# Differential-attention heads: the rotary swap by DMA moves in place of a permutation product

## The chip, the cores and the metric

One NeuronCore of one Trainium2 chip runs the whole program. The metric is device microseconds of one execution, lower is better, as the median of several runs.

## The reference

Two blocks follow one another on 512 tokens of width 1024: a hybrid mixer with a convolutional feed-forward part, and a second block of two layers, the second of which is differential attention. Only that layer bears on the change. It has 8 heads, each with two sub-heads of 64 channels, 512 tokens of queries and 512 + 256 keys and values (the 256 come from a context and are not rotated):

```
q, k, v, gate = project(h, True)          # q and k are rotated: apply_rope(q, cos, sin)
q_c, k_c, v_c, gate_c = project(h_c, False)
o1, o1_c = prefix_attention(q[:, :, :, 0:1], k[:, :, :, 0], v, ...)
o2, o2_c = prefix_attention(q[:, :, :, 1:2], k[:, :, :, 1], v, ...)
return combine(o1, o2, gate)              # o1 - lambda * o2, norm, gate
```

The rotation turns the two halves (32 channels each) of every 64-channel sub-head against each other: out = x * cos + swapped(x) * sin, where the swapped x has its halves exchanged and the part that comes from the second half has its sign turned.

## The kernel before, in words

All matrices are held with channels on the 128 partitions and tokens along the free dimension. Products of float32 are made of three matmuls on values split into a high and a low part. Weights come in blocks of 1 MB on SP's queue into one of two halves of `raw` (function `weights`, L543, which waits until the block before in that half is split); GpSimd splits each block in four pieces into `w_hi` (L648) and `w_lo` (L639), waiting first for the block that TensorE is done with.

In the differential layer TensorE's order is written out by hand (L1448 to L1466). Iteration h of eight projects head h + 1 in 32 chunks (`diff_chunk`, 8 each for query, key, gate and value) and lays the work of head h between them: eight score units (`diff_scores`, before chunks 0, 3, 6, ... 21), turning the value (`diff_turn_v`), four turns of the mixed probabilities (`diff_turn`, L1433, before chunks 8, 14, 20, 28) and four value products (`diff_values`, L1445, before chunks 10, 16, 22, 30). The rotation of the next head's query and key, `diff_rotate`, stands before chunk 19, the fourth chunk of the gate. It multiplies `dq` and `dk` (128x512 float32) by the permutation matrix `sq_c[:, 3, :]` into the PSUM pair `X_PAIR`, at L1400 and L1401. Head 0 is projected ahead of the loop, with its rotation at the same place.

ScalarE copies the projected query to `dq` (L1983), the key to `dk` (L1987, 128x768), the value and the gate out of PSUM, takes the exponentials (L2019) and makes high parts of the rotated query and key (L2007 to L2014) for the scores.

VectorE's order in an iteration (L2799 to L2827) is: `top`, the maximum of a score unit (L2772), eight times; `mix`, the weighted difference of two exponentials (L2781), four times; `copy_turn`, the copy of half a turned tile (L2787), and `out`, four times each. Between `top(h, 6)` and `copy_turn(h, 2)` stands `read_rotated(h + 1)`: two multiplications of the rotated values in PSUM by the sine (L2753 to `dtq`, L2754 to `dtk`). After `copy_turn(h, 2)` comes `rope_sum`: two multiplications by the cosine in SBUF (L2757, L2758) and two additions (L2760, L2761). `low_parts` (L2765 to L2768) ends the preparation; the first scores of the next head wait for it.

The value chunks of TensorE wait for `rot_read`, since they write the same PSUM pair. SP's part of the stage is one call, `weights(STREAM["diff"] + 2, STREAM["diff_out"])` (L617), followed by two loads of `ada_w`.

Of the kernel before, what the change touches and what calls it, by code (L numbers as in the profile page):

```python
# [19 lines left out]
ALU = mybir.AluOpType  # L20
# [3 lines left out]
P = 128  # L24
T = 512
# [12 lines left out]
B_HEADS, B_D = 8, 64  # L38
# [12 lines left out]
STREAM = {}  # L51
# [63 lines left out]
def build(nc, x_t, ctx_t, stream, ada_w, vectors, squares, level_masks, scan_mask, ropes, lora_w, gate_w,  # L115
# [22 lines left out]
    sq_c = fixed("sq_c", [P, 8, P])  # L138
# [24 lines left out]
    sq = reg("sq", [P, KT, T], 16)  # L163
# [327 lines left out]


    q_full = Later(lora_in, 2)
    rot_full = Later(lora_full, 12)
    gate_full = Later(lora_evac, 12)
    vt_full = Later(chunk_end, 1)
    q_evac = Later(exps_in, 2)
# [1 line left out]
    gate_evac = Later(kk_raw, 4)  # L499
    v_evac = Later(kk_sq, 4)  # L500
    vt_evac = Later(kk_sum, 4)
    rot_read = Later(kk_max, 4)
    roped = Later(kk_root, 4)
    qk_high = Later(bonus_in, 4)
    qk_low = Later(bonus_sum, 4)
# [31 lines left out]
    def _(sp):  # L537
# [76 lines left out]
        ada_block(17, 13)  # L614
        ada_block(18, 14)
        ada_block(19, 15)
        weights(STREAM["diff"] + 2, STREAM["diff_out"])  # L617
        for b in (20, 21):
            sp.wait_ge(split_full, STREAM["diff_out"] + b - 21)
            ada_block(b, b - 4)  # L620
# [98 lines left out]
    def _(pe):  # L719
# [648 lines left out]
        def diff_chunk(h, part, k):  # L1368

            A, B = half_of(DIFF_A[h]), half_of(DIFF_A[h] + 1)  # L1370
            w, tile, wide_out = {"q": (A, k, False), "k": (A, KT + k, True), "gate": (B, k, False), "v": (B, KT + k, True)}[part]
            if k == 0:
                if part == "q":
                    pe.wait_ge(split_full, DIFF_A[h] + 1)
                    if h:
                        pe.wait_ge(*gate_evac.at(h))
                elif part == "k":
                    pe.wait_ge(*(vt_evac.at(h) if h else x_centred.at(KT)))
                elif part == "gate":
                    pe.wait_ge(split_full, DIFF_A[h] + 2)  # L1380
                    pe.wait_ge(*q_evac.at(h + 1))
                elif part == "v":
                    pe.wait_ge(*rot_read.at(h + 1))
            if h == 0 and part == "q":
                pe.wait_ge(mh_ready, KT + k + 1)
            hi, lo = w_hi[:, w, tile, :], w_lo[:, w, tile, :]
            own = key_pair(h) if part == "k" else X_PAIR
            spans = ((pairs[own][:, 0, :], 0, T), (pairs[own][:, 1, 0:C], T, TA)) if wide_out else ((banks[G_BANK][:, :], 0, T),)
            for out, a, b in spans:
                pe.matmul(out, hi, h2_hi[:, k, a:b], start=(k == 0), stop=False)  # L1390
                pe.matmul(out, hi, h2_lo[:, k, a:b], start=False, stop=False)  # L1391
            for out, a, b in spans:
                mm = pe.matmul(out, lo, h2_hi[:, k, a:b], start=False, stop=(k == KT - 1))  # L1393
            if k == KT - 1:
                mm.then_inc({"q": q_full.sem, "k": block_done, "gate": gate_full.sem, "v": block_done}[part], 1)

        def diff_rotate(h):
            pe.wait_ge(*q_evac.at(h + 1))
            pe.wait_ge(*k_evac.at(h + 1))
            pe.matmul(pairs[X_PAIR][:, 0, :], sq_c[:, 3, :], dq[:, :], start=True, stop=True)  # L1400
            pe.matmul(pairs[X_PAIR][:, 1, :], sq_c[:, 3, :], dk[:, 0:T], start=True, stop=True).then_inc(rot_full.sem, 1)  # L1401

        def diff_turn_v(h):
            pe.wait_ge(*v_evac.at(h + 1))
# [43 lines left out]
        PARTS = [(part, k) for part in ("q", "k", "gate", "v") for k in range(KT)]  # L1448
        TURN_AT, VALUES_AT = (8, 14, 20, 28), (10, 16, 22, 30)
        for c, (part, k) in enumerate([(part, k) for k in range(KT) for part in ("q", "k")] + PARTS[2 * KT:]):  # L1450
            if c == 19:
                diff_rotate(0)
            diff_chunk(0, part, k)
        for h in range(B_HEADS - 1):
            for c, (part, k) in enumerate(PARTS):
                if c % 3 == 0 and c < 24:
                    diff_scores(h, c // 3)
                if c == 2:
                    diff_turn_v(h)
                if c == 19:  # L1460
                    diff_rotate(h + 1)
                if c in TURN_AT:
                    diff_turn(h, TURN_AT.index(c))
                if c in VALUES_AT:
                    diff_values(h, VALUES_AT.index(c))
                diff_chunk(h + 1, part, k)  # L1466
# [661 lines left out]
    def _(dve):  # L2128
# [620 lines left out]
        low_rows, high_rows = slice(0, 64), slice(64, 128)  # L2749

        def read_rotated(h):
            dve.wait_ge(*rot_full.at(h + 1))
            dve.tensor_tensor(dtq[:, :], pairs[X_PAIR][:, 0, :], rope[:, 1, :], ALU.mult)  # L2753
            dve.tensor_tensor(dtk[:, :], pairs[X_PAIR][:, 1, :], rope[:, 1, :], ALU.mult).then_inc(rot_read.sem, 1)  # L2754

        def rope_sum(h):
            dve.tensor_tensor(dq[:, :], dq[:, :], rope[:, 0, :], ALU.mult)  # L2757
            chain.link(dve.tensor_tensor(dk[:, 0:T], dk[:, 0:T], rope[:, 0, :], ALU.mult))  # L2758
            dve.wait_ge(*rot_read.at(h + 1))
            dve.tensor_tensor(dq[:, :], dq[:, :], dtq[:, :], ALU.add)  # L2760
            dve.tensor_tensor(dk[:, 0:T], dk[:, 0:T], dtk[:, :], ALU.add).then_inc(roped.sem, 1)  # L2761

# [296 lines left out]
def constants():  # L3059

    j, t = np.meshgrid(np.arange(P), np.arange(P), indexing="ij")
    same = (j // CHUNK) == (t // CHUNK)
    sq = np.zeros((P, 9, P), np.float32)
    sq[:, 8] = (np.arange(P)[:, None] % 32 // 16 == np.arange(P)[None, :] // 64) / 16.0
    sq[:, 0] = j == t
    sq[:, 1] = 1
    sq[:, 2] = same
    sq[:, 4] = same & (j < t)
    sq[:, 5] = same & (j <= t)

    def rotation(rows, half):

        r = np.zeros((P, P), np.float32)
        for start in rows:
            for i in range(half):
                r[start + half + i, start + i] = -1
                r[start + i, start + half + i] = 1
        return r
    sq[:, 3] = rotation([0, 64], 32)
    lv = np.zeros((P, 12, P), np.float32)  # L3080
    for n in range(6):
        s = 1 << n
        low = (j // (2 * s) == t // (2 * s)) & (j % (2 * s) >= s) & (t % (2 * s) < s)
        lv[:, n] = low
        lv[:, 6 + n] = low.T
    scan = np.ones((P, T), np.float32)
    scan[:, ::CHUNK] = 0

    def angles(dim):
        n = dim // 4  # L3090
        inv = (np.float32(10000.0) ** (-np.arange(n, dtype=np.float32) / np.float32(n))).astype(np.float32)
        row, c = np.repeat(np.arange(T // 64, dtype=np.float32), 64), np.tile(np.arange(64, dtype=np.float32), T // 64)
        return np.concatenate([row[:, None] * inv, c[:, None] * inv], axis=-1).T
    ropes = np.zeros((2, P, 2, T), np.float32)
    a = angles(32)
    for o in (32, 48, 64, 80):
        ropes[0, o:o + 16, 0] = np.cos(a)
    for o in (0, 96):
        ropes[0, o:o + 16, 1], ropes[0, o + 16:o + 32, 1] = -np.sin(a), np.sin(a)
    b = angles(64)  # L3100
    for o in range(0, P, 32):
        ropes[1, o:o + 32, 0], ropes[1, o:o + 32, 1] = np.cos(b), np.sin(b)
    return {"squares": sq, "level_masks": lv, "scan_mask": scan, "ropes": ropes}


# [15 lines left out]
```

## Time and profile before

| what | value |
|---|---|
| median of 3 runs | 1777.9 us |
| lowest and highest run | 1777.76 and 1782.23 us |
| span of the profiled execution | 1776.4 us (its own time is not listed apart) |
| TensorE busy | 1697.5 us, 96% of the span |
| VectorE, ScalarE, GpSimd busy | 57%, 43%, 54% of the span |
| chain that ended last, by engine | PE 51%, issue 19%, POOL 16%, DVE 9%, ACT 3% |
| rotation matmuls (L1400 and L1401) | 16 instructions each |

The span is the time from the first to the last instruction of one profiled execution; a run's time holds what lies around it too. In the profile PE is TensorE, DVE is VectorE, ACT is ScalarE, POOL is GpSimd and SPq the issues of SyncE's DMA queue. Busy times of matmuls overlap, since they are pipelined. Times in a timeline are microseconds from the start of the span; L and a number is a line of the kernel.

### The profile page before, as it was taken

How to read it: one execution, taken by the hardware profiler on the slowest of the kernel's cores; microseconds unless marked ns; L12 is line 12 of the kernel's file. 1: busy time of each engine (PE TensorE's matmuls, PEld its weight loads, DVE VectorE, ACT ScalarE, POOL GpSimd, SP SyncE). 2: the span in 40 equal slices, each digit the busy share in tenths (PEclk: the TensorE clock that was granted, in tenths of full speed). 3: DMA queues.
4: the chain of work that ended last, by engine and by line, in shares of the span. 5: the costliest groups of instructions: out<-in, count | busy, mean ns of one | idle time of the engine just before them, and what ended most of it. 6: DMA issues, size and time to landing. Idle time of an engine off the chain costs nothing.

```text
span 1776.4 us, 26816 instructions
## 1 busy us (share of the span) xinstructions
PE 1697.5 (96%) x10602; PEld 1393.1 (78%) x10602; DVE 1014.9 (57%) x1276; ACT 763.0 (43%) x1261; POOL 954.4 (54%) x758
## 2 busy tenths in 40 slices
PE   8999999989799999999998999999989999999987
PEld 7677999867488888888787777776877888888765
DVE  4697544575655555201455666667485666666575
ACT  4553767422333333101433565567134444444572
POOL 4443777767099999999356022224554444444062
PEclk9999999989899999999999999999999999999998
DMA  5221000233022222424112000001331111111211
GB/s 191 72 95 48 2 1 2 97 145 157 33 75 101 102 100 94 166 101 170 50 48 72 25 24 1 25 0 57 110 155 48 48 47 44 45 45 46 88 68 48
DMA packets 18870, 126.38 MB, mean 71 GB/s; under 512 B 2096, under 2 KB 2352, under 8 KB 4304
## 3 DMA queue, kind: packets, MB, share of 16 engines
q1 hardware_dynamic: 18624, 124.41, 19.1%
q8 instruction: 75, 1.23, 0.3%
q10 hardware_dynamic: 144, 0.52, 0.1%
q14 instruction: 27, 0.22, 0.0%
HBM read 122.83 MB, written 2.10 MB: 70 GB/s over the span
## 4 chain that ended last, share of the span: by engine, by line
PE 51%; issue 19%; POOL 16%; DVE 9%; ACT 3%; DMA 0%; POOLq 0%; ACTq 0%; DVEq 0%; SPq 0%
POOL w_hi L648 8%; PE banks L1233 5%; POOL cacc L670 4%; PE banks L1212 4%; POOL w_lo L639 3%; PE banks L1390 3%; PE banks L1393 3%; PE banks L1391 3%; PE banks L1095 3%; PE banks L1100 3%; PE banks L1096 3%; PE banks L751 2%; PE banks L1445 2%; PE banks L752 2%; PE banks L753 2%
## 5 line engine op out<-in xcount | busy, mean ns | idle before, releaser
L648 POOL TENSOR_TENSOR w_hi<-raw,der 128x512 fp32r<-128x512 f32 x296 | 341.0, 1162 | 455.8 <-PE banks L1393 184.9
L639 POOL TENSOR_TENSOR w_lo<-raw,w_hi 128x512 fp32r<-128x512 f32 x336 | 468.9, 1408 | 65.9 <-ACT w_hi L1536 65.9
L751 PE MATMUL banks<-h_hi,w_hi 128*128 128x512 f32 x496 | 198.7, 401 | 5.6 <-DVE h_lo L2368 5.3
L752 PE MATMUL banks<-h_lo,w_hi 128*128 128x512 f32 x496 | 194.4, 392 | 0.0
L753 PE MATMUL banks<-h_hi,w_lo 128*128 128x512 f32 x496 | 194.2, 392 | 0.0
L1390 PE MATMUL banks<-h_hi,w_hi 128*128 128x512 f32 (+1 forms) x384 | 146.8, 382 | 0.1
L1391 PE MATMUL banks<-h_lo,w_hi 128*128 128x512 f32 (+1 forms) x384 | 131.5, 358 | 0.0
L2019 ACT ACTIVATE dP<-banks,der 128x768 f32<-128x768 f32 x64 | 57.7, 902 | 159.9 <-DVE der L2772 159.9
L751 PEld LDWEIGHTS banks<-h_hi,w_hi 128*128 128x128 f32 x496 | 93.6, 189 | 35.1 <-issue 12.7
L1393 PE MATMUL banks<-h_hi,w_lo 128*128 128x512 f32 (+1 forms) x384 | 116.5, 358 | 0.0
L698 POOL TENSOR_TENSOR Of<-Of,Ls 128x768 f32<-128x768 f32 x8 | 14.7, 1833 | 186.7 <-DVE Ls L2574 186.7
L752 PEld LDWEIGHTS banks<-h_lo,w_hi 128*128 128x128 f32 x496 | 93.8, 189 | 19.8 <-issue 1.4
L753 PEld LDWEIGHTS banks<-h_hi,w_lo 128*128 128x128 f32 x496 | 93.8, 189 | 19.5
L2772 DVE TENSOR_REDUCE der<-banks 128x1 f32<-128x768 f32 x64 | 60.8, 953 | 70.0 <-PE banks L1426 69.9
L1233 PE MATMUL banks<-Pf,V 128*128 128x512 f32 x192 | 99.2, 598 | 0.3 <-issue 0.3
L1095 PE MATMUL banks<-h_hi,w_hi 128*128 128x512 f32 (+1 forms) x256 | 92.6, 362 | 4.6 <-DVE h_lo L2471 1.8
L2563 DVE TENSOR_REDUCE nmr<-banks 128x1 fp32r<-128x768 f32 x64 | 60.5, 945 | 59.7 <-PE banks L1183 58.9
L670 POOL TENSOR_TENSOR cacc<-glu_s,cacc 128x512 f32<-128x512 f32 x48 | 60.3, 1278 | 63.7 <-ACT glu_s L1634 63.7
L1872 ACT ACTIVATE Pf<-banks 128x512 f32<-128x512 f32 x112 | 66.6, 595 | 62.8 <-PE banks L1212 60.8
L1096 PE MATMUL banks<-h_lo,w_hi 128*128 128x512 f32 (+1 forms) x256 | 86.1, 353 | 0.0
L1390 PEld LDWEIGHTS banks<-h_hi,w_hi 128*128 128x128 f32 x384 | 72.8, 190 | 16.4 <-issue 1.9
L1391 PEld LDWEIGHTS banks<-h_lo,w_hi 128*128 128x128 f32 x384 | 73.1, 190 | 10.3 <-issue 1.9
(491 smaller groups left out, 4152.5 us busy)
## 6 DMA issues: line engine op xcount, KB each, us to landing
raw<-in_stream SPq DMA_DIRECT2D x84, 1024.0 KB, 4.8
ada_raw<-in_ada_w SPq DMA_DIRECT2D x18, 1024.0 KB, 6.9
raw<-in_ada_w SPq DMA_DIRECT2D x4, 1024.0 KB, 4.8
xT<-in_x_t SPq DMA_DIRECT2D x2, 1024.0 KB, 6.1
xT<-in_x_t SPq DMA_DIRECT2D x1, 2048.0 KB, 7.9
ada_end<-in_ada_w SPq DMA_DIRECT2D x2, 1024.0 KB, 5.8
out_t<-z SPq DMA_DIRECT2D x8, 256.0 KB, 2.1
ctxT<-in_ctx_t SPq DMA_DIRECT2D x1, 1024.0 KB, 6.8
```

The lines of the kernel that those rows point to most:

```text
L639: return pool.tensor_tensor(lo[:, h, part(i), :], raw_tiles(half)[:, part(i), :], hi[:, h, part(i), :], ALU.subtract)
L648: pool.tensor_tensor(hi[:, h, part(i), :], raw_tiles(half)[:, part(i), :], one, ALU.mult).then_inc(hi_done, 1)
L670: pool.tensor_tensor(cacc[:, j, :], tap_out[i % 4], cacc[:, j, :], ALU.add).then_inc(conv_done, 1)
L751: pe.matmul(banks[b][:, :], hi, tile(rhs_hi, k), start=(at_k == 0), stop=False)
L752: pe.matmul(banks[b][:, :], hi, tile(rhs_lo, k), start=False, stop=False)
L753: mm = pe.matmul(banks[b][:, :], lo, tile(rhs_hi, k), start=False, stop=(at_k == KT - 1))
L1095: pe.matmul(out, hi, cols(rhs_hi, k0 + k, a, b), start=(k == 0), stop=False)
L1096: pe.matmul(out, hi, cols(rhs_lo, k0 + k, a, b), start=False, stop=False)
L1233: mm = pe.matmul(pairs[1][:, 0, :], v[:, j, :], Pf[:, i % 4, :], start=(j == 0), stop=(j == 5), skip_group_check=True)
L1390: pe.matmul(out, hi, h2_hi[:, k, a:b], start=(k == 0), stop=False)
L1391: pe.matmul(out, hi, h2_lo[:, k, a:b], start=False, stop=False)
L1393: mm = pe.matmul(out, lo, h2_hi[:, k, a:b], start=False, stop=(k == KT - 1))
```

## The change

The permutation product is taken out. In its place SP issues eight DMA moves a head: for the query and for the key, each of the four groups of 32 partitions is moved from `dq` or `dk` to its swapped place in `dtq` or `dtk`. The moves wait for ScalarE's copy of the query and of the key, and count on the semaphore `s_const`. VectorE waits for all eight of a head, multiplies `dtq` and `dtk` in place by the sine table, whose sign is now turned in the first half of each 64 rows, and goes on as before. The value chunks of TensorE wait for the copy of the key instead of `rot_read`. SP's load of weights is cut in pieces, so that the moves of head h stand behind the loads of head h + 1 and ahead of those of head h + 2.

```diff
-        weights(STREAM["diff"] + 2, STREAM["diff_out"])
+        def swap_halves(h):
+            for src, dst, done in ((dq, dtq, q_evac), (dk, dtk, k_evac)):
+                sp.wait_ge(*done.at(h + 1))
+                for r in range(0, P, 64):
+                    sp.dma_start(dst[r:r + 32, :], src[r + 32:r + 64, 0:T]).then_inc(half_moved.sem, 16)
+                    sp.dma_start(dst[r + 32:r + 64, :], src[r:r + 32, 0:T]).then_inc(half_moved.sem, 16)
+
+        first = STREAM["diff"] + 2
+        for h in range(B_HEADS):
+            weights(first, DIFF_A[h] + 4 if h < B_HEADS - 1 else STREAM["diff_out"])
+            first = DIFF_A[h] + 4
+            swap_halves(h)
...
-                    pe.wait_ge(*rot_read.at(h + 1))
+                    pe.wait_ge(*k_evac.at(h + 1))
...
-        def diff_rotate(h):
-            pe.wait_ge(*q_evac.at(h + 1))
-            pe.wait_ge(*k_evac.at(h + 1))
-            pe.matmul(pairs[X_PAIR][:, 0, :], sq_c[:, 3, :], dq[:, :], start=True, stop=True)
-            pe.matmul(pairs[X_PAIR][:, 1, :], sq_c[:, 3, :], dk[:, 0:T], start=True, stop=True).then_inc(rot_full.sem, 1)
...
-            if c == 19:
-                diff_rotate(0)
...
-                if c == 19:
-                    diff_rotate(h + 1)
...
         def read_rotated(h):
-            dve.wait_ge(*rot_full.at(h + 1))
-            dve.tensor_tensor(dtq[:, :], pairs[X_PAIR][:, 0, :], rope[:, 1, :], ALU.mult)
-            dve.tensor_tensor(dtk[:, :], pairs[X_PAIR][:, 1, :], rope[:, 1, :], ALU.mult).then_inc(rot_read.sem, 1)
+            dve.wait_ge(*half_moved.at(16 * HALF_MOVES * (h + 1)))
+            chain.mark(dve.tensor_tensor(dtq[:, :], dtq[:, :], rope[:, 1, :], ALU.mult))
+            chain.mark(dve.tensor_tensor(dtk[:, :], dtk[:, :], rope[:, 1, :], ALU.mult))
...
-            dve.wait_ge(*rot_read.at(h + 1))
...
-        ropes[1, o:o + 32, 0], ropes[1, o:o + 32, 1] = np.cos(b), np.sin(b)
+        ropes[1, o:o + 32, 0], ropes[1, o:o + 32, 1] = np.cos(b), np.sin(b) if o % 64 else -np.sin(b)
```

## Rows read from the trace of the kernel before

**Rows 1.** Windows, seven iterations: stretch, busy us (count) of each engine, clock, DMA.

```profile
core 0: us, PE busy (x) PEld busy (x) DVE busy (x) ACT busy (x) POOL busy (x), PEclk, DMA share, GB/s
1361.18:1675.30 314.12, 313.14 (x1806) 265.58 (x1807) 191.46 (x269) 132.24 (x273) 126.94 (x103) 0.99 0.12 44
```

**Rows 2.** One source line, TensorE: durations in ns, first and last start in us.

```profile
L1400 PE MATMUL banks<-dq,sq_c x16: 591/592/592, 1344.8 to 1657.5; 128*128 128x512 f32 x16
```

**Rows 3.** The chain that ended last, the rotation in iteration 0: start, length, what.

```profile
1388.87 0.86 PE banks L1400 x2
1389.73 0.86 PE banks L1401 x2
```

**Rows 4.** One source line, ScalarE: the copy of the key.

```profile
L1987 ACT ACTIVATE dk<-banks x8: 802/803/813, 1342.9 to 1654.0; 128x768 f32<-128x768 f32 x8
```

**Rows 5.** Timeline of iteration 0 around the rotation: start, length in us, engine, line.

```profile
1385.62 0.80 ACT L1987 ACTIVATE dk<-banks 128x768 f32<-128x768 f32 x1
...
1389.12 0.94 DVE L2772 TENSOR_REDUCE der<-banks 128x1 f32<-128x768 f32 x1
...
1389.80 1.27 POOL L639 TENSOR_TENSOR w_lo<-raw,w_hi 128x512 fp32r<-128x512 f32 x1
...
1391.03 1.04 POOL L648 TENSOR_TENSOR w_hi<-raw,der 128x512 fp32r<-128x512 f32 x1
...
1391.83 0.55 DVE L2787 COPY dPT<-banks 128x384 f32<-128x384 f32 x1
...
1392.03 2.98 POOL L639 TENSOR_TENSOR w_lo<-raw,w_hi 128x512 fp32r<-128x512 f32 x2
...
1392.30 1.58 DVE L2757 TENSOR_TENSOR dq<-dq,rope 128x512 f32<-128x512 f32 x1
...
1393.86 1.50 PE L1445 MATMUL banks<-dV,dPT 128*128 128x128 f32 x12
```

**Rows 6.** Timeline of SP's queue: the load issued when GpSimd's split of head 1 ended.

```profile
1353.29 0.33 SPq L547 DMA_DIRECT2D raw<-in_stream  x1
```

**Rows 7.** DMA issues by line: count, KB each, median us from issue to landing.

```profile
raw<-in_stream SPq DMA_DIRECT2D x84, 1024.0 KB, 4.8
...
out_t<-z SPq DMA_DIRECT2D x8, 256.0 KB, 2.1
...
spread<-in_squares SPq DMA_DIRECT2D x1, 64.0 KB, 2.8
```

**Rows 8.** Two source lines, VectorE: by the sine and by the cosine (min/median/max ns).

```profile
L2753 DVE TENSOR_TENSOR dtq<-banks,rope x8: 691/693/694, 1346.7 to 1659.0; 128x512 f32<-128x512 f32 x8
...
L2757 DVE TENSOR_TENSOR dq<-dq,rope x8: 681/1576/1582, 1347.9 to 1660.6; 128x512 f32<-128x512 f32 x8
```

**Rows 9.** Timeline of iteration 0, from the seventh maximum on.

```profile
1396.80 0.95 DVE L2772 TENSOR_REDUCE der<-banks 128x1 f32<-128x768 f32 x1
...
1399.26 1.02 DVE L2781 SCALAR_TENSOR_TENSOR Pd<-dP,der,dP 128x768 f32<-128x768 f32 x1
...
1400.80 0.82 PE L1433 MATMUL banks<-sq_c,Pd 128*128 128x128 f32 x6
...
1404.53 0.96 DVE L2768 TENSOR_TENSOR KL<-dk,KK 64x768 fp32r<-64x768 f32 x1
...
1406.98 0.40 PE L1425 MATMUL banks<-KK,QQ 128*128 128x512 f32 x1
```

**Rows 10.** Timeline of head 0: last addition, low parts, GpSimd's next split, first scores.

```profile
1352.04 1.78 DVE L2761 TENSOR_TENSOR dk<-dk,dtk 128x512 f32<-128x512 f32 x1
...
1356.86 0.69 DVE L2765 TENSOR_TENSOR QQ<-dq,QQ 64x512 fp32r<-64x512 f32 x1 [3.05 <-ACT KK L2010]
...
1358.58 1.53 POOL L648 TENSOR_TENSOR w_hi<-raw,der 128x512 fp32r<-128x512 f32 x1 [5.32 <-PE banks L1393]
...
1359.22 1.70 DVE L2768 TENSOR_TENSOR KL<-dk,KK 64x768 fp32r<-64x768 f32 x1
...
1361.18 0.47 PE L1425 MATMUL banks<-KK,QQ 128*128 128x512 f32 x1 [2.69 <-DVE KL L2768]
```

**Rows 11.** Timeline of the last projected head: TensorE's third product with the values.

```profile
1662.19 1.50 PE L1445 MATMUL banks<-dV,dPT 128*128 128x128 f32 x12
```

More of the change, by code:

```diff
@@ L493, in build @@
     q_full = Later(lora_in, 2)
-    rot_full = Later(lora_full, 12)
     gate_full = Later(lora_evac, 12)
@@ L501, in build @@
     vt_evac = Later(kk_sum, 4)
-    rot_read = Later(kk_max, 4)
+    half_moved = Later(s_const, 96)
+    HALF_MOVES = 8
     roped = Later(kk_root, 4)
@@ L3069, in constants @@
     sq[:, 5] = same & (j <= t)
[L3071 to L3079, printed above, removed]
     lv = np.zeros((P, 12, P), np.float32)
```

## The prediction

> **What bounds the kernel now.** I read the span first, then the windows of the differential-attention stage, then the timeline of one head on all engines, then single source lines, then the DMA issues. In the stretch in which the seven repeated iterations run, TensorE is busy for 313.14 of 314.12 us [rows 1]: there it is TensorE's order of work that sets the end, and any microsecond taken out of it counts until another engine is late. VectorE is busy 191 us and GpSimd 127 us in the same stretch, so neither is the bound on average; what matters is when each has its piece ready. Numbers of an iteration are those in which head 0 is scored and head 1 projected. From the first rotation to the last there are (1657.5 - 1344.8) / 7 = 44.7 us an iteration [rows 2], and six of them run the same way with GpSimd at work beside them, so one is worked out for all; the rotation of head 0 and that of head 7 (at 1657 us) stand apart.
>
> **What is removed from TensorE.** The rotation is two float32 products, each of two instructions: sixteen on a line for eight heads [rows 2]. Busy times of matmuls overlap, so I take the chain that ended last, which counts each stretch once: 0.86 us for the query's product and 0.86 for the key's, one behind the other, 1.72 us [rows 3]. That is at most 8 x 1.72 = 13.8 us.
>
> **What is added on the DMA queue.** Eight moves of 64 KB a head. The four of the query can be issued when the query is copied, a dozen microseconds before the key, while SP has nothing else to issue; they are hidden. The four of the key wait for its copy, which takes 0.80 us and in the iteration shown ends at 1385.62 + 0.80 = 1386.42 [rows 4, 5]. Behind that wait stands SP's load of the second next weight block, which cannot go before GpSimd's split ends at 1392.03 + 2.98 = 1395.01 [rows 5], so the wait costs the weights nothing. In the last head the wait also holds two loads of ada_w; their first reader comes after the values of head 7 are projected, at 1675.30 [rows 1], about 20 us after the key is copied, against 1.6 us of issues and a few of transfer: nothing. An issue occupies SP for 0.33 us [rows 6]; I take 0.4 from issue to issue, so the last one goes 1.2 us behind the first. No transfer from SBUF to SBUF stands in the trace. The nearest rows to landing are 2.1 us (256 KB out), 2.8 us (64 KB in) and 4.8 us (1024 KB in) [rows 7]. I take 2.8, the row of the same size, and keep 2.1 and 4.8. The key has landed 0.1 + 1.2 + 2.8 = 4.1 us after its copy, at 1390.5. The Trainium skill (DMA: Bandwidth & Descriptors, Anatomy of one DMA) gives about 2.0 us fixed plus bytes over 436 GB/s; by it the key lands 0.6 us earlier, an estimate from that page, and the sum stays the same but for head 7, which gains up to 0.6 us more.
>
> **What changes on VectorE, and this decides.** The two multiplications by the sine read PSUM now and take 0.69 us in all eight heads [rows 8]. After the change both of their inputs are in SBUF. The multiplication by the cosine is that very form (two SBUF inputs, 128x512) and takes 0.68 us at its least and 1.58 us at its median [rows 8]. The timeline shows why: the one at 1392.30 ends at 1393.88, 0.6 us after GpSimd's piece that began at 1392.03 would end by the 1.27 us of its like, and GpSimd's next piece is late in turn: two pieces take 2.98 us in place of 2.5 [rows 5]. So the two engines take turns, instruction by instruction, and each VectorE instruction waits out the piece that is running. GpSimd splits a block in pieces without a gap until 1395.0, and was at it before 1389.80, just across the moved multiplications.
>
> **An iteration, worked through.** VectorE is free for the sine at 1389.12 + 0.94 = 1390.06 [rows 5]. Landing at 1390.5 does not matter, as GpSimd's piece from 1389.80 holds it off until 1391.05 [rows 5]. First multiplication to 1391.65 (0.6 of its own behind a wait, as above); GpSimd's next piece, 1.0, to 1392.65; second multiplication to 1393.25; then the copy of the turned tiles, 0.55 [rows 5], to 1393.8. TensorE without the rotation would start the values product at 1393.86 - 1.72 = 1392.14, or about 1392.5 with a short wait for the exponential that frees the score bank ahead of it. It cannot before 1393.85. It starts at 1393.86 today [rows 5]. So the whole 1.72 us is given back there, five instructions later. Next, GpSimd has two pieces left (1.25 each). It runs one to 1394.5; cosine of the query to 1395.1; last piece to 1396.35; cosine of the key to 1396.95; two additions at 0.6 each. The reduction that starts at 1396.80 today [rows 9] starts at 1398.2, or 1.4 us late. From it hang an exponential, the reciprocal and the mix; the mix starts at 1399.26 and takes 1.02 [rows 9], so it is ready at 1401.7 in place of 1400.3. TensorE turns its result at 1400.80 today [rows 9] and will have to wait until 1401.75: a loss of 0.95 us against today. ScalarE's copies and VectorE's low parts are also 1.4 us late: the low part of the key ends at 1405.5 today and the next scores start at 1406.98 [rows 9], slack 1.5 us, and the scores themselves move by 0.95; no further stall. **Six such heads: +5.7 us.**
>
> **Head 0.** Its rotation, roping and low parts are a chain that TensorE already waits out: 2.69 us before the first scores at 1361.18 [rows 10]. The key's copy ends at 1342.9 + 0.8 = 1343.7 [rows 4], it lands at about 1347.8, and the multiplication in the trace starts at 1346.7 [rows 8]. GpSimd's split ran until 1353.2, when SP issued the next load [rows 6]. Four instructions take turns with it now and four would then (both sine, both cosine), so it ends about 0.5 later, at 1353.7; but behind it come the cosine of the key and both additions, 0.6 each, until 1355.6, where today the last addition ends at 1353.8 [rows 10]: +1.8. Then the low parts would start at 1356.86 + 1.8 = 1358.7. GpSimd's next split starts when the values of head 0 are projected, at 1358.58 today [rows 10] and at 1356.9 without the rotation. Today one of the four low parts meets it (1.70 us [rows 10] instead of 0.96 [rows 9]). Then all four do: after the two high pieces, to 1358.9, the sequence is 0.6, 1.25, 0.6, 1.0, 0.9, 1.25, 0.9, which ends at 1365.4. That is 4.5 us behind 1360.9. **Head 0: +4.5 us**, bounded by +1.1 (only the later landing counts) and +6.
>
> **Head 7.** GpSimd splits nothing there, so the multiplications stay at 0.6 to 0.7. The key's copy ends at 1654.8 [rows 4], it lands at 1658.9, the tiles are copied by 1660.7. TensorE would reach the values product at 1660.5 and starts it at 1662.19 today [rows 11]: **-1.4 us**; the rest of the head has over 1 us of slack.
>
> **Sum.** 4.5 + 5.7 - 1.4 = +8.8 us. The profiled execution's span is 1776.4 us; its own time is not listed apart, and the median of the runs is 1777.9, 1.5 above the span, which I take as what lies around it. 1777.9 + 8.8 gives 1786.7 us, 0.5% slower.
>
> **Rivals.** (1) Faster: VectorE's moved multiplications cost no more than today. For it: they are short, and VectorE is idle a good third of the stretch. Then an ordinary iteration keeps about 1.5 of the 1.72 us, so does head 7, and head 0 loses the 1.1 us of its later landing: 7 x -1.5 + 1.1 = -9.4, or 1768.5 us. It decides if the sine multiplications take 0.7 us in the six middle heads. Against it: the median of 1.58 [rows 8]. Chance 0.13. (2) No change: only one of the two multiplications meets a piece of GpSimd, so that the tiles are copied 1 us earlier and the mix is late by half as much. An iteration then lies between 0.7 us gained and 0.2 lost; with head 0 and head 7 as above that is 6 x -0.7 + 3.1 = -1.1 to 6 x 0.2 + 3.1 = +4.3, or 1777 to 1782 us. Chance 0.17, as the pieces leave no gap before 1395.0 [rows 5]. (3) Moves that land late, at the upper bound of 4.8 us: landing at 1392.5, behind two more pieces, copy of the tiles at 1396.3; the values product is 2.5 us late and the mix then is not the limit. 6 x 2.5 + 4.5 + 0.5 for head 7 = +20, or 1798 us. For it: eight moves share one queue. Against: the row of 64 KB. Chance 0.13. My own case keeps 0.57.
>
> **How the numbers follow.** A change of 0.3%, 5.3 us, is about what a measurement of this kernel can tell from none. Faster by more: rival 1, 0.13. Within: rival 2, and 0.01 for the lower edge of my own case (head 0 at its lower bound: 1.1 + 5.7 - 1.4 = +5.4), 0.18. Slower: the rest, 0.69. The range goes from 1775 (all of rival 2, with the earlier landing in head 7) to 1797 (the near side of rival 3), leaving rival 1 and the worst of rival 3 outside.
>
> **What would show it.** In the profile after: no matmul on the rotation lines; the sine multiplication with a minimum of about 0.7 and a median of 1.3 to 1.8 us; before the values product of the third query tile a wait of TensorE of some 1.3 us for VectorE's tile copy, six times; before the fourth turn a wait of some 0.9 us for the mix; before the first scores of head 0 a wait of 8 to 9 us in place of 2.7; and VectorE not waiting for the moves for longer than a microsecond outside head 0. I am wrong if distances between iterations come out under 44.72 us (then the stalls were covered), and wrong in the price of the moves if VectorE's idle time before the sine multiplication is over 1 us in the middle heads.

## The result, and the profile after

The changed kernel takes 1792.62 us in the median of four runs (1789.95 to 1796.77), the kernel before 1780.07 us on the same chip: a ratio of 1.0077, 95% interval 1.0058 to 1.0095. Timed again beside later experiments, on a chip where the kernel before had 1782.46 us, it took 1789.32 us: 1.0044, interval 1.0027 to 1.0061. So it is slower: by the two ratios by 8 and by 14 us, by the medians by 7 and by 13 us, where +8.8 was forecast. Ratios leave out the few runs that fell out of line at a much lower clock (in experiment 2 one of ten, at 2801.92 us). The span of the profiled execution went from 1776.4 to 1788.9 us.

First the length of the heads. The start of the key's copy on ScalarE is the same instruction in both kernels [rows 4], so the distance from one to the next is the price of a head. Before it was 44.72 us; after it is 45.20 us in five of the six middle heads and 45.76 in the sixth. One middle head on TensorE and VectorE, in the timeline (start, length, engine, line; in brackets the idle time before it and who ended it). The key's copy starts at 1529.68:

```profile
1533.18 0.94 DVE L2774 TENSOR_REDUCE der<-banks 128x1 f32<-128x768 f32 x1
...
1533.86 1.28 POOL L652 TENSOR_TENSOR w_lo<-raw,w_hi 128x512 fp32r<-128x512 f32 x1
...
1534.38 1.31 DVE L2756 TENSOR_TENSOR dtq<-dtq,rope 128x512 f32<-128x512 f32 x1 [0.26 <-DMA dtk<-dk]
...
1535.10 1.49 POOL L661 TENSOR_TENSOR w_hi<-raw,der 128x512 fp32r<-128x512 f32 x1
...
1535.61 1.52 DVE L2757 TENSOR_TENSOR dtk<-dtk,rope 128x512 f32<-128x512 f32 x1
...
1536.55 3.41 POOL L652 TENSOR_TENSOR w_lo<-raw,w_hi 128x512 fp32r<-128x512 f32 x2
1537.06 0.55 DVE L2789 COPY dPT<-banks 128x384 f32<-128x384 f32 x1
1537.53 1.28 DVE L2760 TENSOR_TENSOR dq<-dq,rope 128x512 f32<-128x512 f32 x1
...
1537.66 1.60 PE L1452 MATMUL banks<-dV,dPT 128*128 128x128 f32 x12 [0.78 <-DVE dPT L2789]
1538.73 1.77 DVE L2761 TENSOR_TENSOR dk<-dk,rope 128x512 f32<-128x512 f32 x1
...
1541.75 0.95 DVE L2774 TENSOR_REDUCE der<-banks 128x1 f32<-128x768 f32 x1
...
1545.29 0.87 PE L1440 MATMUL banks<-sq_c,Pd 128*128 128x128 f32 x6 [0.42 <-DVE Pd L2783]
```

It is the same chain as [rows 5] and [rows 9], with the rotation gone from TensorE and both sine multiplications (L2756, L2757) at 1.31 and 1.52 us where they were 0.69 [rows 8]. VectorE's wait for the moves is 0.26 us and lies outside these lengths; what is over 0.69 us in them is GpSimd's pieces. TensorE, which had been free of such waits, stands still 0.78 us for the tile copy behind them and 0.42 us for the mix behind the roping. TensorE's waits from 1370 to 1672 us (engine, line, waited for: us in total, times, longest):

```profile
PE banks L1452 <- DVE dPT L2789: 5.9, 6, 2.0
...
PE banks L1440 <- DVE Pd L2783: 2.6, 8, 0.4
...
PE banks L1432 <- ACT dP L2022: 1.3, 6, 0.2
```

In the kernel before the same view has one entry for TensorE's matmuls:

```profile
PE banks L1433 <- DVE Pd L2781: 0.5, 3, 0.2
```

One head as a window, from key copy to key copy, first in the kernel before and then in the change (the columns are those of [rows 1]):

```profile
1430.35:1475.07 44.72, 44.55 (x261) 37.73 (x260) 27.93 (x38) 19.00 (x42) 19.89 (x17) 1.00 0.13 48
```

```profile
1529.68:1574.88 45.20, 43.61 (x257) 36.76 (x256) 29.12 (x38) 18.86 (x41) 20.80 (x17) 1.00 0.18 59
```

TensorE is idle for 45.20 - 43.61 = 1.59 us of it, in four waits (0.78, 0.42, 0.22 and 0.15 us), where it was idle for 0.17 us in one. But its busy time fell by only 44.55 - 43.61 = 0.94 us, not by the 1.72 us of the rotation. The 0.78 us between them I read as the price of stopping and starting: around a wait the last matmul runs out alone and the next one starts alone. The values product that waited takes 1.60 us here and 1.50 in [rows 5]; the turn takes 0.87 and 0.82 in [rows 9]. So a head has 1.42 us more of waits, 0.78 us of stopping and starting and 1.72 us less work: +0.48.

The sine lines as groups (durations ns min/median/max), and what VectorE waited for:

```profile
L2756 DVE TENSOR_TENSOR dtq<-dtq,rope x8: 694/1269/1365, 1352.6 to 1671.2; 128x512 f32<-128x512 f32 x8
its engine sat idle before it (us, times) until:
  DMA dtk<-dk: 11.0, 8
```

Of these 11.0 us, 6.31 us are head 0's, 1.33 us those of one middle head and 1.78 us the last head's. The moves by line (KB each, us from issue to landing), and some of the eight issues of head 0 on SP:

```profile
dtq<-dq SPq DMA_DIRECT2D x32, 64.0 KB, 3.3
dtk<-dk SPq DMA_DIRECT2D x32, 64.0 KB, 2.0
```

```profile
1346.12 0.56 SPq L623 DMA_DIRECT2D dtq<-dq  x1
1346.72 0.59 SPq L624 DMA_DIRECT2D dtq<-dq  x1
...
1348.62 0.59 SPq L623 DMA_DIRECT2D dtk<-dk  x1
...
1350.52 0.59 SPq L624 DMA_DIRECT2D dtk<-dk  x1
```

An issue holds SP for 0.59 us, 0.63 from one to the next, against 0.33 for the load in [rows 6]. In head 0 the key's copy started at 1346.53 and was done at 1347.33, but its first move was issued at 1348.62, as the query's four stood ahead. Head 0's chain then runs into GpSimd's next split (DVE, then GpSimd, then TensorE):

```profile
1362.02 1.06 DVE L2767 TENSOR_TENSOR QQ<-dq,QQ 64x512 fp32r<-64x512 f32 x1 [3.05 <-ACT KK L2013]
1363.10 1.66 DVE L2768 TENSOR_TENSOR QQ<-dq,QQ 64x512 fp32r<-64x512 f32 x1
1364.77 1.70 DVE L2769 TENSOR_TENSOR KL<-dk,KK 64x768 fp32r<-64x768 f32 x1
1366.48 1.93 DVE L2770 TENSOR_TENSOR KL<-dk,KK 64x768 fp32r<-64x768 f32 x1
```

```profile
1360.50 2.04 POOL L661 TENSOR_TENSOR w_hi<-raw,der 128x512 fp32r<-128x512 f32 x2 [4.00 <-PE banks L1406]
```

```profile
1368.66 0.77 PE L1432 MATMUL banks<-KK,QQ 128*128 128x512 f32 x1 [8.24 <-DVE KL L2770]
```

All four low parts are long where one was [rows 10], and the wait before the first scores is 8.24 us in place of 2.69. From the key's copy to these scores it is 22.13 us; before, 18.31 (1361.18 - 1342.87).

Something follows from that wait which the prediction does not have. The first five microseconds from the first scores on, in the kernel before and in the change (granted clock third from the right):

```profile
1361.18:1366.18 5.00, 5.00 (x19) 4.18 (x20) 0.96 (x1) 1.70 (x4) 5.00 (x5) 0.66 0.02 3
```

```profile
1368.66:1373.66 5.00, 5.00 (x15) 4.12 (x16) 0.96 (x1) 0.99 (x2) 3.12 (x3) 0.50 0.17 29
```

A granted clock of 0.50 is the lower of TensorE's two levels, 1.2 GHz. In the change it fell to that level while TensorE stood idle for 8.24 us, and it was still there 5 us after the scores began. From the first scores to head 1's key copy, where no rotation lies in either kernel, it is 25.42 us, before 24.44. In experiment 1 below, where the wait was 2.70 us and the clock 1.00 in the five microseconds behind it, it was 23.24.

**Where the 12.5 us are.** They add up over the starts of the same instructions: +3.7 at head 0's key copy, of which 3.0 arise between 1308 and 1318 us, in the layer norm ahead of the stage (taken up below); +4.8 from there to head 1's key copy (47.55 against 42.75), of which 3.8 lie before the first scores and 1.0 behind them, at the lower clock; +3.4 in the six middle distances (5 x 0.48 + 1.04); -1.0 in the last head, up to its values; +1.6 from there to the end. Of the last, 1.0 arises between 1760 and 1770 us of the kernel before, where the lower clock sets in earlier in the change; the kernel of experiment 2, which has no moves, rises there by as much. The changed stage itself makes 4.8 + 3.4 - 1.0 = +7.2 us.

### The profile page after: what moved, and what is told of

The parts are those of the page before. It is cut to its first block, busy times and chain, and to the rows that moved or that the text cites. A ratio compares the mean times of both kernels' runs of the same rounds, so it can differ in the third digit from the quotient of the medians.

```text
span 1788.9 us, 26800 instructions
## 1 busy us (share of the span) xinstructions
PE 1695.5 (95%) x10570; PEld 1391.0 (78%) x10570; DVE 1023.2 (57%) x1276; ACT 762.1 (43%) x1261; POOL 959.7 (54%) x758
## 4 chain that ended last, share of the span: by engine, by line
PE 45%; issue 20%; POOL 16%; DVE 12%; ACT 4%; DMA 1%; SPq 1%; POOLq 0%; ACTq 0%; DVEq 0%
POOL w_hi L661 8%; PE banks L1246 5%; POOL cacc L683 4%; PE banks L1225 3%; POOL w_lo L652 3%; PE banks L1108 3%; PE banks L1113 3%; PE banks L1109 3%; PE banks L1403 2%; PE banks L1406 2%; PE banks L764 2%; PE banks L1404 2%; PE banks L765 2%; PE banks L766 2%; DVE Pd L2783 1%
```

## The experiments

My theory was: moved to SBUF inputs, the sine multiplications take turns with GpSimd's pieces; VectorE is late with the tile copy and the mix; TensorE waits there. Rivals: the landing of the moves is what is late; or VectorE's order is too long by itself, whatever GpSimd does. Ratios are to the kernel before, timed in turns on the same chip.

**1. The sine multiplications read PSUM.** It leaves out the use of the swapped tiles: both multiplications take what stands in one PSUM bank, and TensorE waits for them before it writes that bank again, as before the change.

```diff
-                    pe.wait_ge(*k_evac.at(h + 1))
+                    pe.wait_ge(*rot_read.at(h + 1))
...
-            chain.mark(dve.tensor_tensor(dtq[:, :], dtq[:, :], rope[:, 1, :], ALU.mult))
-            chain.mark(dve.tensor_tensor(dtk[:, :], dtk[:, :], rope[:, 1, :], ALU.mult))
+            dve.tensor_tensor(dtq[:, :], pairs[X_PAIR][:, 0, :], rope[:, 1, :], ALU.mult)
+            dve.tensor_tensor(dtk[:, :], pairs[X_PAIR][:, 0, :], rope[:, 1, :], ALU.mult).then_inc(rot_read.sem, 1)
```

> The eight moves and VectorE's wait for them stay; the two sine multiplications read their first input from PSUM (both from the first bank of the pair) instead of the moved tiles, so they have one SBUF input, and the value chunks of TensorE wait for them as in the kernel before. The output is not the reference's: the swapped halves are not used. Theory 1, taking turns with GpSimd: the multiplications take 0.7 us in every head, the tile copy comes before TensorE reaches the values product, and the distance of two middle iterations falls from 45.2 us to 43.0 to 43.4; the run is 9 to 12 us under the kernel after, at a ratio to before of 0.998 to 1.001. Theory 2, the moves come too late: the distance stays at 45.0 or more, since the moves and the wait are unchanged. Theory 3, SP's queue or the loads behind the moves cost: the same as theory 2.

Measured: 1775.83 us, ratio 0.996 [0.9945, 0.9975]. The moves, VectorE's wait for them and its order are those of the change; TensorE's wait for the multiplications is that of the kernel before. It is faster than the kernel before. Line L2758, the key's sine multiplication:

```profile
L2758 DVE TENSOR_TENSOR dtk<-banks,rope x8: 680/681/683, 1359.7 to 1665.8; 128x512 f32<-128x512 f32 x8
```

None of the eight is longer beside GpSimd. Distances are 44.02 to 44.08 in the first three middle heads and 44.30 in the others, 0.9 to 1.2 us under the change, but above the 43.0 to 43.4 that I expected. Yet the ratio came out under the one expected, since head 0 gained as well: 18.75 us from its key copy to the first scores, and 41.99 us to head 1's key copy in place of 47.55. That head is no clean test, as TensorE's wait is back: it stands still 1.92 us before the value chunks, and GpSimd's next split starts 16.1 us after the key's copy and not 14.0. The middle heads are clean, as TensorE does not wait for the multiplications there. Their timeline shows why they gained less than expected: the next two instructions meet the pieces in their place.

```profile
1532.56 0.68 DVE L2758 TENSOR_TENSOR dtk<-banks,rope 128x512 f32<-128x512 f32 x1
1533.15 0.55 DVE L2791 COPY dPT<-banks 128x384 f32<-128x384 f32 x1
1533.62 1.78 DVE L2761 TENSOR_TENSOR dq<-dq,rope 128x512 f32<-128x512 f32 x1
1535.32 1.77 DVE L2762 TENSOR_TENSOR dk<-dk,rope 128x512 f32<-128x512 f32 x1
```

**2. No moves.** The sine multiplications read the unswapped query and key from SBUF; the swap is left out.

```diff
-            swap_halves(h)
...
-            dve.wait_ge(*half_moved.at(16 * HALF_MOVES * (h + 1)))
-            chain.mark(dve.tensor_tensor(dtq[:, :], dtq[:, :], rope[:, 1, :], ALU.mult))
+            dve.wait_ge(*q_evac.at(h + 1))
+            dve.wait_ge(*k_evac.at(h + 1))
+            chain.mark(dve.tensor_tensor(dtq[:, :], dq[:, :], rope[:, 1, :], ALU.mult))
...
```

> The eight moves are left out, and the sine multiplications read the query and the key as they are, from SBUF, after waiting for ScalarE's two copies: two SBUF inputs, no DMA. The output is not the reference's: the halves are not swapped. Theory 1: the distance of two middle iterations stays at 45.0 to 45.2 us, since the multiplications still take turns with GpSimd's split; head 0 gains the 5.3 us by which the moves land behind the key's copy, less what the turns take, so from its first chunk to its first scores 38.7 us fall to 34 to 36; in all 3 to 6 us under the kernel after. Theory 2, late moves: the distance falls to 43.2 and the run is 14 us under the kernel after.

Measured: 1781.84 us, ratio 1.0003 [0.9984, 1.0022]. The distance is 45.19 to 45.27 us, the same as with the moves. In five of the six middle heads the moves cost nothing, in one 0.6 us. In head 0 they cost 5.4 us: from key copy to first scores it is 16.75 us here, 22.13 with them. That is more than I expected, as is the whole gain. But late moves alone don't cost that: in experiment 1 they land just as late (the sine multiplication starts 6.04 us after the key's copy) and it is 18.75 us, 0.4 more than before the change.

**3 and 4. VectorE's order.** In the third kernel the copy of the turned tiles goes ahead of the sine multiplications; in the fourth the top half of the next maximum also goes ahead of the cosine multiplications. The fourth:

```diff
             top(h, 6)
-            read_rotated(h + 1)
             copy_turn(h, 2)
-            rope_sum(h + 1)
+            read_rotated(h + 1)
             top(h, 7)
+            rope_sum(h + 1)
```

> The same work as the kernel after in another order: VectorE's copy of the turned tiles comes before the two sine multiplications instead of behind them. Theory 1: the wait before the third values product (0.8 us in five iterations, 2.0 in one) goes, but the second place stays: the maximum of the last unit starts no earlier, the mix is as late, and the wait before the fourth turn grows from 0.4 to about 1.3 us, so that the distance stays at 45.0 to 45.2 us and the run within 0.1% of the kernel after. A theory in which only the values product is held up says 44.2 and 6 us less.

> As the one before, and the maximum of the last score unit comes before the multiplications by the cosine as well. Theory 1: both places at which TensorE waits are cleared, the roping is ready in time for the next head's scores, and the distance falls to 43.1 to 43.5 us, 10 to 12 us under the kernel after and a ratio to before of 0.998 to 1.002 with head 0 unchanged. Theory 2, late moves: VectorE then stands idle for the moves all the same and the distance stays over 44.5.

Measured: 1788.07 us (ratio 1.0046 [1.0027, 1.0066]), distances 45.2 to 45.4; and 1778.02 us (0.9982 [0.9961, 1.0003]), distances 43.5. With the copy first, TensorE's wait only moves down the chain: the wait for the mix is 10.2 us in all where it was 2.6. With the maximum first as well it is down to 0.8:

```profile
PE banks L1440 <- DVE Pd L2783: 10.2, 12, 1.6
```

```profile
PE banks L1440 <- DVE Pd L2783: 0.8, 5, 0.2
```

The first fence is the third kernel, the second the fourth. So the turns with GpSimd cost a head as much as stands behind them on VectorE for TensorE: with nothing urgent behind them, 1.2 of the 1.72 us are kept. These kernels also price the stops. Less the rotation's 1.72 us a head's busy time would be 44.55 - 1.72 = 42.83 us. It is 43.10 in the fourth kernel with two waits, 43.32 in the third with three and 43.61 in the change with four, while the kernel before has one: some 0.25 us for each stop more. From key copy to first scores it stays at 22.16 and 22.14 us.

**5. The change once more**, to see how much of its profile repeats.

> The changed kernel once more, unchanged. Two questions. (a) Where do the 3 us of the middle layer norm come from, which the profiles of the change and of three of four experiments show and those of before and of the kernel without moves do not? If they belong to the change, they stand in this profile too: the drift against before rises by about 3 us between 1308 and 1318 us. If they are chance, there is about an even chance that they don't. (b) Key copy to key copy: five distances of 45.2 us again, and any head with a slow issue on SP 0.5 us longer; if slow issues are chance they stand in other heads or are gone. Ratio to before 1.006 to 1.009.

Measured: ratio 1.0044 [1.0027, 1.0061], under the 1.006 to 1.009 that I expected. Key copy to scores 22.13 us, and four middle distances of 45.16 to 45.18, as in the first profile; the fifth is again long, 45.74, and the sixth 47.39, where the granted clock is 0.96 and TensorE busy for 45.0 us. In both profiles one key move on SP takes much longer to issue than 0.59 us, in the same three last heads (1.71, 1.00, 1.20 us, here 1.43, 1.53, 1.49), and behind the first of them the wait before the values is 2.00 us in place of 0.78:

```profile
1576.26 1.71 SPq L624 DMA_DIRECT2D dtk<-dk  x1
```

```profile
1584.07 1.60 PE L1452 MATMUL banks<-dV,dPT 128*128 128x128 f32 x12 [2.00 <-DVE dPT L2789]
```

Both fences are of the first profile. It is no chance: in all ten profiles of kernels with moves it is the second key move of each of the last three heads, at 0.90 to 1.71 us. Why that issue takes so long was not found.

**6. GpSimd's split held back.** All of the change is kept, but the split of each later weight block waits until the pair is roped. This takes GpSimd out of the way of the very instructions that I blamed.

```diff
+        for i in range(1, B_HEADS):
+            if i >= 2:
+                pool.wait_ge(*roped.at(i))
+            split(DIFF_A[i], 0, DIFF_A[i] // 2)
...
+            split(DIFF_A[i] + 1, 1, (DIFF_A[i] + 1) // 2)
```

> All of the change is kept; only GpSimd's split of the weights of heads 2 to 7 starts after VectorE has made the roped pair of the head before, so that no piece of it meets the multiplications. My theory (the two engines take turns, which makes VectorE late): sine multiplications 0.69 us in the middle heads, distance between key copies 43.1 to 43.4 us in place of 45.2, head 0 as with the change (38.5 to 38.7 us from first chunk to first scores), total about 11 us under the changed kernel, ratio to before 0.995 to 1.000. Rival (the order of five instructions on VectorE is too long by itself, moves and copies of tiles included): distance stays at 44.7 or more. Rival (the split then comes too late for the weights): TensorE waits for GpSimd before the next chunk, and the distance grows past 45.2.

Measured: 1792.36 us, ratio 1.0071 [1.0047, 1.0094], distances 45.6 to 46.8. My forecast of 11 us of gain failed outright, though the mechanism it rested on did what it should: the sine multiplications are back at 0.69 us. The timeline of a middle head shows what came in their place.

```profile
1485.72 0.69 DVE L2766 TENSOR_TENSOR dtq<-dtq,rope 128x512 f32<-128x512 f32 x1 [2.20 <-DMA dtk<-dk]
1486.33 0.69 DVE L2767 TENSOR_TENSOR dtk<-dtk,rope 128x512 f32<-128x512 f32 x1
...
1493.43 1.76 DVE L2793 SCALAR_TENSOR_TENSOR Pd<-dP,der,dP 128x768 f32<-128x768 f32 x1
...
1496.42 1.45 DVE L2777 TENSOR_TENSOR QQ<-dq,QQ 64x512 fp32r<-64x512 f32 x1
1497.89 1.68 DVE L2778 TENSOR_TENSOR QQ<-dq,QQ 64x512 fp32r<-64x512 f32 x1
1499.58 1.96 DVE L2779 TENSOR_TENSOR KL<-dk,KK 64x768 fp32r<-64x768 f32 x1
```

The mix is at 1.76 us, where it was 1.02 [rows 9], and the low parts are at 1.45, 1.68 and 1.96, where one was 0.96 [rows 9]; the next scores wait for those. In the head shown VectorE stands idle 2.20 us for the moves besides, which land 1.0 us later behind the key's copy than in the two heads before it, and TensorE waits 0.87 us before the values product. Why they land later was not found. The pieces have to lie somewhere, and in this head every place has two-input instructions of VectorE in it that TensorE waits for. GpSimd beside the multiplications was not the worst place.

**7. Head 0's second split held back**, on top of the fourth kernel: the second block of head 1 is split after head 0's low parts.

```diff
...
+            split(DIFF_A[i], 0, DIFF_A[i] // 2)
+            if i == 1:
+                pool.wait_ge(*qk_low.at(1))
+            split(DIFF_A[i] + 1, 1, (DIFF_A[i] + 1) // 2)
```

> The kernel with the copy of the turned tiles and the top half of the row maximum first on VectorE, and beside it the second weight block of head 1 is split only after the four low parts of head 0 are made. My theory (in head 0 four low parts each wait out a piece of GpSimd): low parts fall from 1.0 to 1.9 us to about 0.95 and the stretch from first chunk to first scores from 39.4 to between 35.5 and 36.3 us; distances stay at 43.5 us; total 3 to 4 us under the kernel without this edit. Rival (head 0 is long because of the later landing of the key's moves): the stretch stays above 38 us.

Measured: 1774.6 us, ratio 0.9968 [0.9948, 0.9987], under both kernels. Key copy to first scores is 19.15 us in place of 22.14, and the last low part is at 0.96 us in place of 1.93:

```profile
1358.75 0.96 DVE L2780 TENSOR_TENSOR KL<-dk,KK 64x768 fp32r<-64x768 f32 x1
```

So 3.0 of head 0's 3.8 us were GpSimd's turns in the low parts. They and experiments 1 and 2 are not at odds: without the moves the low parts come early enough that three of four miss the split. In experiment 1 it is the same three of four: they are 2.0 us later than there, but the split starts 2.2 us later too. The moves and the longer sine multiplications made them late, and the split made that dear.

**8. Both waits, and head 0's query moves issued by ScalarE's queue**, so that the key's moves need not stand behind them.

> Both waits of GpSimd, the copy of the turned tiles and the top half of the maximum first, and the four query moves of head 0 issued by ScalarE's queue in place of SP's, so that the key's four moves go straight behind the key's copy. My theory: the sine of head 0 starts 4.6 to 5.0 us after the key's copy begins in place of 6.0, the stretch from first chunk to first scores is 34 to 35.3 us, distances 43.1 to 43.5 us; total between 8 and 13 us under the changed kernel, ratio to before 0.993 to 0.998. Rival (landing is set by something else than the queue of issues): the sine of head 0 still starts 6 us after the copy.

Measured: 1787.72 us, ratio 1.0032 [1.0015, 1.0049], where I expected 0.993 to 0.998; distances 45.1 to 47.1: the wait of experiment 6 takes back what the others gave. Head 0 is worth a look. Its sine multiplication starts 4.94 us after the key's copy and not 6.03, as I expected; its first scores come after 18.98 us, only 0.17 sooner than in the seventh kernel. The multiplication of the key by the cosine now starts before GpSimd's split ends and takes 1.78 us; in the seventh it started behind it and took 0.68. What lands earlier meets one more piece, so the end of GpSimd's split sets the end of head 0's roping.

**9. The kernel before, with the edits of the seventh.** It tells whose gain that is.

> The kernel before, with the rotation on TensorE, given the two edits of the best version: the copy of the turned tiles and the top half of the maximum stand first on VectorE, and the second weight block of head 1 is split after the low parts of head 0. It tells how much of the best version's gain is the change's and how much the edits'. My theory: TensorE was busy for 313.14 of 314.12 us without them, so they have nothing to give but one low part of head 0 that is met once (1.70 in place of 0.96 us): distance 44.7 us, the stretch from first chunk to first scores 33.4 to 34.1 us, ratio to before 0.998 to 1.001. Rival (the edits are good by themselves, with or without the change): ratio 0.995 to 0.998.

Measured: 1779.06 us, ratio 0.9983 [0.9968, 0.9998], distances 44.8 as before, key copy to scores 17.66 us (-0.65, the one low part). With the rotation on TensorE the new order gives nothing in the middle heads; the gain of 1.1 us a head needs change and order together. The eleventh run, on the same chip, is 3.8 us under this one.

**10. GpSimd's last loop written out, no wait added.**

> The changed kernel with GpSimd's last loop written out for the differential heads, in the form of the last three kernels, but with no wait added: the order of every engine is that of the change. Distances 45.2 us and 38.6 us from first chunk to first scores, as with the change. It asks one thing: whether the 3 us of the middle layer norm hang on how the program lies. If so, the rise between 1308 and 1318 us is gone here as in the three kernels with the loop written out, and the ratio to before is 1.003 to 1.006; if the rise is chance, it is there or not, and a median of some ten runs stays at 1.004 to 1.008 as with the change.

Measured: 1788.08 us, ratio 1.0047 [1.0027, 1.0067], distances 45.30 to 45.34 and one of 47.51, key copy to scores 22.19 us. It is the change with 0.1 us more a head; in the long head the granted clock was 0.96. The layer norm's rise, which this run asked about, is there (3.3 us), so it does not go with the loop written out.

**11. The seventh kernel again.**

> The best version once more, in more rounds: ratio to before between 0.9955 and 0.998, distances 43.6 us. If the gap to before was luck of the profile alone, the ratio comes out above 0.999.

Measured: 1775.22 us, ratio 0.9966 [0.9949, 0.9982], distances 43.6 us. This version, 6 us under the kernel before and by the ratios (1.0044 and 0.9966) some 14 under the change, is the best that was found.

**The three microseconds of the layer norm** need no moves. The kernel before in its profile, the change in its, and the ninth, which has no moves at all (windows 1313 to 1316 us, granted clock third from the right):

```profile
1313.00:1316.00 3.00, 1.73 (x38) 1.56 (x27) 3.00 (x5) 0.16 (x1) 2.73 (x3) 0.80 1.05 431
```

```profile
1313.00:1316.00 3.00, 3.00 (x16) 3.00 (x16) 1.13 (x2) 1.46 (x2) 3.00 (x3) 0.50 1.01 422
```

```profile
1313.00:1316.00 3.00, 3.00 (x15) 3.00 (x15) 0.92 (x2) 1.46 (x2) 3.00 (x3) 0.50 1.01 423
```

The ninth kernel rises by 3.1 us against the kernel before in that stretch, like the change. The seventh and the eleventh are one and the same program, with moves, and rise by 0.0 and 1.4 us. At head 0's key copy, ahead of all that was changed, these two stand at 1340.81 and 1345.20 us, 4.4 us apart. So profiles differ here whatever the kernel has; what sets it was not found. It may be one reason why two measurements of the same change gave 1.0077 and 1.0044; no run shows that.

## Why the prediction was right, and where its terms were off

**The mechanism held.** That the 1.72 us would be given back by two-input multiplications that take turns with GpSimd is shown from two sides: with one input in PSUM the change gains (experiment 1), and without moves the middle heads cost the same (experiment 2). Both of its waits are there, at the instructions named, but shorter: 0.78 us in place of 1.3 before the values product (2.00 in one head), and 0.42 in place of 0.9 before the turn, in five heads of six. The Trainium skill (SBUF — State Buffer, Who interferes with whom) says that a VectorE instruction with two SBUF inputs and a GpSimd instruction that reads SBUF exclude each other for a whole instruction, and that one with a single SBUF input does not contend. Both halves agree with the runs: 1.27 to 1.52 us at the median with two, 0.68 to 0.69 with one.

**Middle heads: +0.48 us each, not +0.95.** One term was too long, VectorE's stretch of four multiplications and a tile copy. The tile copy ends 7.93 us after the key's copy starts, where the working had 8.2, and the last multiplication at 10.82, where it had 11.3. So the maximum behind them is 0.9 us later against the key's copy than before, not 1.4, and the turn that waits for the mix starts at 15.61 us in place of 15.18: +0.43, to which the rest of the head adds 0.05. The price of the stops, which I had not counted, is no term on top, as it lies inside the time up to that last wait. The tile copy did not cost exactly the rotation's 1.72 us: TensorE started the values product 7.98 us after the key's copy, against 8.24 before.

**The moves.** I took 0.4 us from issue to issue and 2.8 to landing. They were 0.63 and 2.0. That the errors nearly cancel is luck: the sum is 4.1 us by the forecast and 3.9 measured, and VectorE waits 0.26 us in an ordinary middle head. The slow issues, which I did not foresee, make it wait 1.33 us in one middle head, over the microsecond that I had named as the sign of a wrong price, and add 0.56 us to that head. The fit that I quoted from the Trainium skill (DMA: Bandwidth & Descriptors, Anatomy of one DMA) stands there for DMAs that GpSimd issues, and these are SP's; it gives 2.15 us for 64 KB, an estimate from that page, where the key's moves took 2.0.

**Head 0: +3.8 us to the first scores, forecast +4.5, and +1.0 behind them, forecast nothing.** The sum had no term for the clock, which was at 0.50 for the five microseconds behind the wait; that the head as a whole costs 4.8 us and not far from 4.5 is luck. The wait is 8.24 us, inside the 8 to 9 I gave. The path there was partly another: my landing was 4.1 us after the copy ends, or 4.9 after it starts, and the multiplication started 6.03 after it, since I had called the query's moves hidden. In head 0 they are not. Its chunks for query and key alternate, so that the query is copied just ahead of the key: the first of its moves is issued at 1346.12, 0.4 us before the key's copy starts, and not a dozen. Experiment 8 shows that it mattered little, as GpSimd's split set the end of the roping.

**Head 7: -1.0 us, forecast -1.4.** Its wait before the values is 0.44 us. VectorE stands idle 1.78 us for the moves there, one of which took 1.20 us to issue. Without moves, in experiment 2, the values product comes 1.7 us earlier than before the change, the whole of the rotation.

**The sum.** The stage costs +7.2 us by the profile, where the sum had +8.8. The other 5.3 of the 12.5 us lie outside it, 4.0 of them in places where profiles of kernels without moves rise as well, and the forecast has nothing to say of them. So the mechanism and the size in the stage were forecast; how near the whole comes to the measured medians is in part luck.

**The rivals.** That the sine costs no more: refuted by its durations, and experiment 1 shows that it would indeed have been faster. That only one multiplication meets GpSimd: both do, in every middle head. Late landing: not in five middle heads of six; in the sixth in part, and in head 0 together with the turns.

## What to carry to other kernels

Taking work from the engine that sets the end pays only as far as the engines behind it are on time; look first at what stands in the queue directly behind the replaced instructions, and put what the bounding engine waits for ahead of them. Where an operand moves from PSUM to SBUF, the instruction can become twice as long beside GpSimd, though its shape is the same. Holding GpSimd back isn't a cure by itself: its pieces go elsewhere, and help only where VectorE has no two-input work that someone waits for. And a long wait of the bounding engine can cost more than its length: look at the granted clock behind it.

## What was not expected of the hardware

- Issuing a 64 KB move from SBUF to SBUF occupied SP for 0.59 us, a 1024 KB load 0.33 us; and the second key move of each of the last three heads took 0.90 to 1.71 us, in all ten profiles of kernels with moves. ScalarE's queue took 0.60 to 0.61 us for the same move.
- A stop of TensorE cost more than its wait: some 0.25 us of busy time each, in three kernels with one, two and three stops more than the kernel before.
- Behind a wait of 8.24 us TensorE worked 5 us at a granted clock of 0.50, and the stretch up to the next key copy was 1.0 us longer than behind a wait of 2.69 us.
- One and the same program (experiments 7 and 11) had its lower clock in different parts of a layer norm in two profiles, worth 1.4 us; among different kernels it was up to 3.3 us, with moves and without.
